# A two-layer hybrid trunk: the scan's products moved between turns, and the second norm's shift moved from GpSimd to VectorE

**Trace summary.** One profiled execution on the slowest core, in us unless ns is written; L12 is line 12 of the kernel. 1 busy time (PEld: TensorE's weight loads), 2 busy tenths in 40 slices (PEclk: granted clock), 3 DMA queues, 4 the chain that ended last, 5 costly groups with the idle time before them and its releaser, 6 DMA issues.

```text
span 1449.1 us, 34951 instructions; the slowest of 8 cores (1441.6 to 1449.1 us)
## 1 busy us (share of the span) xinstructions
PE 1267.7 (87%) x13032; PEld 789.0 (54%) x13116; DVE 865.7 (60%) x1534; ACT 697.9 (48%) x1350; POOL 414.1 (29%) x520
## 2 busy tenths in 40 slices
PE   3777899988799988999967879999887999889998
PEld 3444344565478877544433534346645878764443
DVE  1458588353855566545593859954455656663557
ACT  2469887545244443322234879955443444432220
POOL 1134111152545443200033530004344454421000
PEclk9899899999899999999988979999999999999999
DMA  9913666161000004566415234023400000155452
GB/s 189 198 34 46 74 73 88 20 88 16 15 3 17 18 3 74 89 101 87 56 20 84 55 39 69 1 33 45 60 1 16 17 4 18 33 87 77 70 87 117
DMA packets 83028, 80.59 MB, mean 56 GB/s; under 512 B 7856, under 2 KB 75568, under 8 KB 82864
## 3 DMA queue, kind: packets, MB, share of 16 engines
q0 software_dynamic: 62656, 58.04, 29.1%
q1 hardware_dynamic: 20208, 20.31, 4.6%
HBM read 125.62 MB, written 10.75 MB: 94 GB/s over the span
## 4 chain that ended last, share of the span: by engine, by line
PE 67%; DVE 11%; issue 7%; ACT 7%; DMA 4%; POOL 2%; SPq 0%; DVEq 0%; ACTq 0%; POOLq 0%
PE pp L913 9%; PE pp L818 5%; PE pp L495 5%; PE pp L824 5%; PE pp L904 4%; PE pp L592 4%; PE ps L629 3%; DMA x<-xin 3%; PE ps L913 3%; DVE arena L1325 3%; DVE arena L1333 2%; PE pp L680 2%; PE pp L662 2%; DVE scr L1543 2%; PE pp L505 2%
## 5 line engine op out<-in xcount | busy, mean ns | idle before, releaser
L1138 ACT ACTIVATE arena<-pp 128x1024 bf16<-128x1024 f32 x160 | 161.6, 1023 | 23.6 <-PE pp L592 17.1
L913 PE MATMUL pp<-hT,wr 128*128 128x512 bf16 x580 | 138.6, 379 | 0.6
L1325 DVE TENSOR_TENSOR arena<-pp,arena 128x512 f32<-128x512 f32 (+2 forms) x121 | 79.0, 653 | 90.0 <-ACT arena L1287 83.2
L1543 DVE RECIPROCAL scr<-ps 64x512 f32<-64x512 f32 x32 | 107.4, 3355 | 32.1 <-PE ps L629 31.6
L1287 ACT ACTIVATE arena<-pp 128x512 f32<-128x512 f32 x74 | 44.2, 597 | 150.3 <-PE pp L913 146.6
L592 PE MATMUL pp<-arena 100*128 100x512 bf16 x320 | 99.3, 394 | 9.3 <-ACT arena L1138 3.4
L1336 DVE TENSOR_REDUCE arena<-scr 128x8 f32<-128x768 f32 (+2 forms) x68 | 49.2, 743 | 79.0 <-ACT scr L1165 75.9
L629 PE MATMUL ps<-arena 128*128 128x512 bf16 x308 | 94.3, 386 | 1.6 <-issue 0.4
L913 PEld LDWEIGHTS pp<-hT,wr 128*128 128x128 bf16 x592 | 57.8, 98 | 69.4
L1895 POOL DMA_DIRECT2D wr<-w_in x32 | 28.8, 903 | 200.6 <-PE pp L904 94.9
L495 PE MATMUL pp<-hT,wr 128*128 128x512 bf16 x303 | 72.2, 394 | 6.2 <-ACT hT L1006 4.5
(11 more groups left out here) (364 smaller groups left out, 3113.6 us busy)
## 6 DMA issues: line engine op xcount, KB each, us to landing
wr<-w_in POOLq DMA_DIRECT2D x28, 1024.0 KB, 11.9
wm<-w_mod POOLq DMA_DIRECT2D x16, 512.0 KB, 7.5
wr<-w_br POOLq DMA_DIRECT2D x6, 1024.0 KB, 12.4
wr<-w_mod POOLq DMA_DIRECT2D x4, 1024.0 KB, 25.9
x<-xin SPq DMA_DIRECT2D x8, 512.0 KB, 27.4
wr<-w_o POOLq DMA_DIRECT2D x4, 1024.0 KB, 12.5
y<-x SPq DMA_DIRECT2D x8, 512.0 KB, 2.6
nckv<-arena SPq DMA_DIRECT2D x16, 128.0 KB, 1.7
```

The costliest lines, as they stand in the source:

```text
L913: x = pe.matmul(out=gl[:], lhsT=wgp[:, kc, (oc_ % 4) * 128:(oc_ % 4 + 1) * 128], rhs=hT[:, kc, hf * 512:(hf + 1) * 512], start=(kc == 0), ...
L1138: act.activation(out=PT[idx % 3], in_=SP2.tile("S", l, idx)[:], func=AF.Exp, scale=SC).then_inc(*act_attn.up(("PT", l, idx)))
L1325: return dve.tensor_tensor(out=out, in0=in0, in1=in1, op=op)
L1543: dve.reciprocal(out=rden[own], in_=po[ones]).then_inc(*dve_attn.up())
```

**Old kernel.**

| | before |
|---|---|
| median of 3 runs | 1449.55 us (1448.47 to 1450.01) |
| the profiled execution's own time | 1450.66 us |
| its span, slowest core | 1449.1 us |
| spans of the eight cores | 1441.6 to 1449.1 us |
| granted TensorE clock, mean of core 0 | 0.965 |
| PE, DVE, ACT, POOL busy | 87%, 60%, 48%, 29% |

**Task.**

```python
def _layer(x, mod, p, cache=None):
    shift, scale, gate = jnp.split(mod, 3, axis=-1)
    h = _rms(x, p['norm_g']) * (1 + scale) + shift
    proj = h @ p['w_in']
    ...
    y = jnp.sum(gates * yb, axis=2) @ p['w_o']
    x = x + gate * y

def _gdn_chunk(q, k, v, g, beta, s0):
    ...
    A = jnp.where(strict, jnp.einsum('nbhid,nbhjd->nbhij', kb, kc) * decay, 0.0)
    Tinv = lax.linalg.triangular_solve(A + eye, jnp.broadcast_to(eye, A.shape),
                                       left_side=True, lower=True, unit_diagonal=True)
    u = Tinv @ vb
    w = Tinv @ (kb * jnp.exp(gc)[..., None])

    def step(S, xs):
        qi, ki, ui, wi, gi, di = xs
        v_new = ui - wi @ S
        att = jnp.einsum('bhid,bhjd->bhij', qi, ki) * di
        o = (qi * jnp.exp(gi)[..., None]) @ S + att @ v_new
        gl = gi[..., -1:]
        S = S * jnp.exp(gl)[..., None] + jnp.einsum('bhcd,bhce->bhde', ki * jnp.exp(gl - gi)[..., None], v_new)
        return S, o
```

**Modification.** On TensorE the state's product (DS) moves from turn 5 to turn 7; the output product (O) of direction 0 follows it in the same turn (it was at turn 6), and that of direction 1 comes at turn 10 (it was at turn 8). VectorE takes the mask product M one turn later and the outputs two turns later; ScalarE takes the second exponential of the masks (Dn) one turn earlier, both from the second step on. At the join, VectorE scales and shifts each block itself with one buffer xs, GpSimd's loads of weights no longer have the shifts between them, and TensorE transposes a block one block earlier.

```diff
@@ -136,7 +136,7 @@
             signal("act_" + s) for s in ("mod", "norm", "a", "attn", "b", "c", "gdn", "merge"))
         dve_mod, dve_norm, dve_a, dve_attn, dve_b, dve_c, dve_gdn, dve_merge = (
             signal("dve_" + s) for s in ("mod", "norm", "a", "attn", "b", "c", "gdn", "merge"))
-        pool_a, pool_gdn, pool_b, pool_c, pool_norm = (signal("pool_" + s) for s in ("a", "gdn", "b", "c", "norm"))
+        pool_a, pool_gdn, pool_b, pool_c = (signal("pool_" + s) for s in ("a", "gdn", "b", "c"))
 
         d_const, d_tab, d_row, d_rowp, d_y = (signal("d_" + s, 16) for s in ("const", "tab", "row", "rowp", "y"))
         d_x = [signal("d_x%d" % i, 16) for i in range(8)]
@@ -343,7 +343,7 @@
         gsb = r.buf([2, 512])
         mtmp = r.buf([2, 512])
         g_row, s_row = r.buf([1024]), r.buf([1024])
-        xs = [r.buf([1024]) for _ in range(2)]
+        xs = r.buf([1024])
         hb = [x[:, 512:1024].bitcast(BF16) for x in (scr, scr2)]
 
 
@@ -477,7 +477,7 @@
 
             def norm_hT(tb):
                 ps = bank(TRB, ("hT", tb), act_norm, ("hT", 1, tb))
-                w.wait_ge(*pool_norm.at("hb", tb))
+                w.wait_ge(*dve_norm.at("hb", tb))
                 for kc in range(8):
                     x = pe.transpose(out=ps[:, kc * 128:(kc + 1) * 128], in_=hb[tb % 2][:, kc * 128:(kc + 1) * 128], identity=identb[:])
                 x.then_inc(*pe_norm.up(("hT", tb)))
@@ -854,16 +854,14 @@
                 for h in range(4):
                     x = pe.matmul(out=CB[d][:, h * 128:(h + 1) * 128], lhsT=Rb[s_ % 2][d][:, h, :], rhs=xv[d][:, h, :], start=True, stop=True)
                 x.then_inc(*pe_gdn.up(("U",) + k))
-                yield True
-                yield True
+                for _ in range(4):
+                    yield True
                 w.wait_ge(*pool_gdn.at(*("kp",) + k))
                 w.wait_ge(*dve_gdn.at(*("vn",) + k))
                 for h in range(4):
                     x = pe.matmul(out=CB[d][:, h * 128:(h + 1) * 128], lhsT=kp[s_ % 2][d][:, h, :], rhs=xv[d][:, h, :], start=True, stop=True)
                 x.then_inc(*pe_gdn.up(("DS",) + k))
-                yield True
-                if d == 1:
-                    yield True
+                for _ in range(3 * d):
                     yield True
                 if s_ or d:
                     e = (l, s_ - 1 + d, 1 - d)
@@ -948,10 +946,9 @@
                         for kc in range(8):
                             x = pe.matmul(out=ps[:], lhsT=mT[:, kc, tb * 128:(tb + 1) * 128], rhs=wo[:, kc, :], start=(kc == 0), stop=(kc == 7))
                         x.then_inc(*pe_merge.up(("y", l, tb, hh), ("used", l, ("wo", hh)), ("end", l)))
-                    if l == 0 and tb >= 3:
-                        norm_hT(tb - 3)
+                    if l == 0 and tb >= 2:
+                        norm_hT(tb - 2)
                 if l == 0:
-                    norm_hT(5)
                     silu_zT(1, "za", pe_a, act_a, (0,))
                     norm_hT(6)
                     norm_hT(7)
@@ -1208,7 +1205,8 @@
                     w.wait_ge(*dve_gdn.at("attT", l, s_ - 1, d))
                 act.activation(out=Dk[d], in_=v4(AB[d]), func=AF.Exp).then_inc(*act_gdn.up(("D",) + k))
                 yield True
-                yield True
+                if s_ == 0:
+                    yield True
                 w.wait_ge(*pe_gdn.at(*("Gs",) + k))
                 if s_ >= 1:
                     w.wait_ge(*pe_gdn.at("PT", l, s_ - 1, d))
@@ -1370,9 +1368,11 @@
 
             def norm_xs(tb):
                 norm_root(1, tb)
+                stt(xs, x32[:, tb, :], stat[:, 8 + tb:9 + tb], g_row, ALU.mult, ALU.mult).then_inc(*dve_norm.up(("xs", tb)))
+                w.wait_ge(*dve_norm.now())
                 if tb >= 2:
-                    w.wait_ge(*pool_norm.at("hb", tb - 2))
-                stt(xs[tb % 2], x32[:, tb, :], stat[:, 8 + tb:9 + tb], g_row, ALU.mult, ALU.mult).then_inc(*dve_norm.up(("xs", tb)))
+                    w.wait_ge(*pe_norm.at("hT", tb - 2))
+                tt(hb[tb % 2], xs, s_row, ALU.add).then_inc(*dve_norm.up(("hb", tb)))
 
             def mod_row(i):
                 w.wait_ge(*pe_norm.at("row", i))
@@ -1722,6 +1722,8 @@
                 tt(attT[s_ % 3][d], v4(AB[d]), Dk[d], ALU.mult).then_inc(*dve_gdn.up(("attT",) + k))
                 yield True
                 yield True
+                if s_:
+                    yield True
                 w.wait_ge(*pe_gdn.at(*("kk",) + k))
                 w.wait_ge(*act_gdn.at(*("Dn",) + k))
                 tt(Mf[d], v4(AB[d]), Mf[d], ALU.mult).then_inc(*dve_gdn.up(("M",) + k))
@@ -1773,8 +1775,7 @@
                 if s_ >= 1:
                     w.wait_ge(*act_gdn.at("Sb", l, s_, d))
                 tt(Sc[d], Sa[d], v4(CB[d]), ALU.add).then_inc(*dve_gdn.up(("S",) + k))
-                yield True
-                for _ in range(2 * d):
+                for _ in range(3 + 2 * d):
                     yield True
                 if s_ >= 4:
                     w.wait_ge(*pe_gdn.at(*("O",) + k))
@@ -2047,26 +2048,10 @@
                     w.wait_ge(*pe_mod.at("modh", *before))
                 pool.dma_start(out=wm[:], in_=w_mod[l][:, k * 256:(k + 1) * 256].rearrange("(k p) c -> p k c", p=128)).then_inc(*d_wm.up(("wm", l, k)))
 
-            def norm_hb(tb):
-                w.wait_ge(*dve_norm.at("xs", tb))
-                if tb >= 2:
-                    w.wait_ge(*pe_norm.at("hT", tb - 2))
-                pool.tensor_tensor(out=hb[tb % 2], in0=xs[tb % 2], in1=s_row, op=ALU.add).then_inc(*pool_norm.up(("hb", tb)))
-
             for k in range(4):
                 load(0, ("mod", k))
             for l in range(2):
-                if l:
-                    load(l, "za")
-                    load(l, "wA1")
-                    for tb in range(7):
-                        norm_hb(tb)
-                    load(l, "wA0")
-                    norm_hb(7)
-                    rest = ("wuq", ("wkv", 0), ("wkv", 1))
-                else:
-                    rest = ("za", "wA0", "wA1", "wuq", ("wkv", 0), ("wkv", 1))
-                for name in rest:
+                for name in ("za", "wA0", "wA1", "wuq", ("wkv", 0), ("wkv", 1)):
                     load(l, name)
                 w.wait_ge(*d_tab.at("tab", 0))
                 w.wait_ge(*act_norm.at("hT", l, 7))
```

**Predicted.** VectorE was taken to set the pace at the join, and TensorE to be nearly always busy in the scan. 1449.55 - 4 (join) - 0.2 gave about 1445.3 us, 8 in 10 within 1441.3 to 1448.7.

**After the run.** Run time stayed within half a per cent, down by 0.42%.

| | before | after |
|---|---|---|
| median of 5 runs each, taken side by side | 1449.55 us (1447.50 to 1450.01) | 1443.21 us (1441.58 to 1445.55) |
| ratio after to before | | 0.9958, 95% interval 0.9945 to 0.9972 |
| profiled execution's own time | 1450.66 us | 1443.21 us |
| mean span of the eight cores in it | 1444.7 us | 1437.9 us |

The kernel is faster by 0.42%, 6.3 us.

The account below looks back on a forecast made before the run.

Parts of the forecast that it names:

- VectorE's lost 1.7 us a block: Join: add into x takes 2.39 us beside GpSimd's shift, 0.69 without; moving the shift shortens a block about 0.3 us.
- The order of the transposes: Join: TensorE transposes block 5 one block earlier, so z's half product starts near 756.5 us, not 760.35, ending near 765.
- The join's 4 us: Join of the layers: the last copy ends near 768 us instead of 772.1, 4 us saved, all on the path.
- The scans at zero: Scan steps: +0.15 to +0.3 us at the third first-kind product, -0.15 to -0.25 elsewhere; about zero a step.
- The way to slower: Scans: engine order blocks ScalarE or VectorE 0.5 us a step, 8 us, less the join's 4: 1453.5 us; slower 0.07.

**Why the prediction was right on the time, and where its steps were off.**

The prediction was 1445.3 us, 1441.3 to 1448.7, and faster; measured were 1443.21 us, inside that range. The main cause of the gain is the join of the layers: the stretch from the first y product to the second layer's attention projection fell from 66.0 to 61.0 us, and it fell to 61.1 us when only the join was changed and both scans were left as they were. That is 5.0 of the 6.8 us by which the mean span of the cores fell. In whole times the join by itself is less sharp: median 1446.40 us against 1449.22 for the kernel before, and 3.3 us less in the mean span of the dies at full clock.

**VectorE's lost 1.7 us a block: right.** The prediction read from the trace that the second add into x takes 2.39 us beside GpSimd's shift and 0.69 us without one, and it priced the shift on VectorE at 1.28 us and a block at 0.3 us less. Measured: all adds at 0.69 us, the shift 1.23 us, and 5.85 us from one block's add to the next (749.16 to 755.01 us) where it was 6.22 us (751.34 to 757.56 us). That is 0.37 us a block. Which operations suffer is seen in the timeline before, core 0 (it also has the wait of TensorE that the next point is about):

```profile
...
756.77 0.68 DVE L1325 TENSOR_TENSOR arena<-pp,gate_bc 128x512 f32<-128x512 f32 x1
...
759.54 1.01 PE L482 MATMUL psb<-identb,scr 128*128 128x128 bf16 x8 [5.61 <-POOL scr L2054]
...
763.27 2.35 POOL L2054 TENSOR_TENSOR scr<-arena 128x1024 bf16<-128x1024 f32 x1 [3.88 <-DVE arena L1333]
763.57 3.14 DVE L1333 SCALAR_TENSOR_TENSOR arena<-x,stat,arena 128x1024 f32<-128x1024 f32 x1 [0.17 <-DVE stat L1362]
```

The product that reads PSUM (pp) and one SBUF tensor took 0.68 us although a GpSimd shift began at 757.06 us, inside it; it had begun 0.29 us ahead of that shift, so it alone does not tell the kind of operation from the order in which the two began. The add of two SBUF tensors that began at 757.56 us, inside the shift, took 2.39 us, and the scaled copy, which reads two SBUF tensors, took 3.14 us instead of 1.28. The Trainium skill, SBUF — State Buffer, section "Who interferes with whom", states that a VectorE instruction with two SBUF inputs contends with a GpSimd instruction that reads SBUF, and that one with a single SBUF input does not; the trace agrees with both, the second on this one product.

**The order of the transposes: the right sign for the wrong reason.** The prediction said that block 5 is transposed one block earlier and that the z product therefore starts 3.85 us sooner and still takes some 8.5 us. The start did move, by 3.3 us (44.7 to 41.4 us behind the first y product), but the order has hardly a part in that: with VectorE's shift and TensorE's old order it moved to 41.7 us, with the new order and GpSimd's shift only to 44.3 us. What the order changes is the clock. Before, TensorE did its last y products early and then stood idle 5.61 us ahead of block 5's transposes (the row at 759.54 us above), with 1.07 us of work between 752 and 760 us. The granted clock before, core 0 (the columns are the stretch, its length, busy us and instructions of PE, PEld, DVE, ACT and POOL, then the clock, the DMA share and GB/s):

```profile
core 0: us, PE busy (x) PEld busy (x) DVE busy (x) ACT busy (x) POOL busy (x), PEclk, DMA share, GB/s
752.00:760.00 8.00, 1.07 (x13) 0.95 (x14) 7.46 (x7) 2.25 (x4) 3.52 (x2) 0.74 0.00 1
760.00:762.00 2.00, 2.00 (x10) 0.94 (x8) 1.68 (x4) 0.31 (x1) 0.00 (x0) 0.50 0.00 0
```

and after, core 3:

```profile
core 3: us, PE busy (x) PEld busy (x) DVE busy (x) ACT busy (x) POOL busy (x), PEclk, DMA share, GB/s
748.00:753.00 5.00, 3.21 (x18) 1.35 (x16) 4.51 (x7) 2.25 (x4) 1.37 (x2) 1.00 0.00 0
753.00:760.00 7.00, 7.00 (x40) 3.35 (x39) 6.31 (x9) 2.25 (x4) 2.23 (x4) 1.00 0.87 98
```

With the clock at 0.50, which is 1.2 GHz, in its first part, the half product of z took 7.8 to 9.5 us in the eight cores (8.7 on average); at 1.00, 2.4 GHz, throughout, it took 6.9 us in all of them. With TensorE's old order and VectorE's shift it took 8.0 to 9.3 us behind 5.24 us of idleness; with the new order and GpSimd's shift 6.9 us in seven of eight cores. In that last kernel the clock still fell in four of these seven, but during the y products ahead of the transposes, and it had risen again when the z product began. The Trainium skill, TensorE: Matmul & The Clock Gate, section "What's actually happening", states that the array falls to 1.2 GHz when it has been idle and returns to 2.4 GHz under work; the runs here agree.

**The join's 4 us: too small by 1 us.** The prediction had the last copy into hT end some 4 us sooner. It ended 52.0 us behind the first y product in all eight cores, where it had been 56.2 to 57.8 us, 5.1 us sooner on average. The term that was missed is this clock: the z product began 3.3 us sooner, not 3.85, and took 1.8 us less on average, which the prediction had left as it was. VectorE's shift alone gave 3.6 us, the order alone 1.1, both 5.0.

**The scans at zero: sign unproved, steps better than said.** The prediction expected about zero in a step. Of the products of the first kind (the first of the two in each round of the matrix inversion) it let the fourth lose its wait of 0.15 us, which it did, and put 0.15 to 0.3 us ahead of the third, where ScalarE's copy would queue behind two exponentials. Measured were 0.15 us, and the exponentials are not what it waits for: with the change they start at 491.24 and 491.73 us, the TensorE product (L824) that the copy reads ends at 492.14, and the copy starts at 492.24. With only the products moved the exponentials stand behind the copies, and the wait is 0.15 us as well. What the earlier exponential gives is another thing: it no longer holds up the q-k products behind it, which take 0.62 us instead of 0.76 in the step that was read. The gain needs both moves: with only the products moved, the six steps took 135.2 and 134.8 us, no less than before; with only the masks moved 134.7 and 134.6; with both 133.9 and 133.8. The prediction had no term for what the exponential's move frees. It also missed the seventh step, where TensorE had waited 0.9 us for VectorE's add of the outputs, and it missed that the tail gives some back: the last output product comes later, and from the seventh step's end to the y products there are 0.5 us more in the first layer and 1.3 in the second. What in the tail costs this was not isolated; the granted clock is part of it, since in the second layer's tail it was at 0.50 for 6.4 us on average after and 3.4 before. In sum the first layer from scan to y products took 322.5 us before and 320.5 after, the second 317.6 and 317.5.

**The way to slower did not come:** no engine was blocked for 0.5 us a step.

**Still open.** With the scans changed alone the kernel's median was 1463.45 us, and even the dies at full clock had a mean span of 1444.0 us, against 1443.2 before, although the steps of both scans were shorter there. With the join changed alone it was 1439.9 us, and with both 1437.7. So the scans' change went with 2.2 us less beside the join's and with 0.8 us more by itself, a difference that is hardly clear of the scatter between dies. The profiled execution with the scans changed alone shows where it was longer: from the scans' first steps to the y products it was 2 us shorter in the first layer, as with the whole change, but the second layer's attention, convolution and chunk MLP, whose instructions the change leaves alone, took 316.6 to 318.1 us in five of the six cores that never fell to 0.81, and 314.2 in the sixth, where the mean before was 314.2. The clock was at 0.50 for 30 to 34 us of it in those five and for 20 us in the sixth. Whether the scans' change has a part in that clock, and in how often it falls to 0.81, stays open; only the join's share of the gain is shown.

**What to carry to other kernels.**

When two engines share a chain, look at what the lighter one's operation does to the other's: an operation of 2.3 us moved off GpSimd cost VectorE 1.2 us and gave it back 1.7. Work that TensorE could do early can be worth more as a filler between two waits: behind 5.2 to 5.6 us of idleness the next product ran at half clock in its first part. Here the new order alone was worth 1.1 us, and 1.3 us beside the moved shift, with no product removed. And moves that look independent can need each other: two rearrangements that gave about nothing each gave 1.0 us a scan together.

**What the runs showed of the hardware that was not expected.**

Where sixteen products of 3.6 us stood decided the granted clock of what followed: with TensorE idle for 5.2 to 5.6 us ahead of the transposes, the half product of z behind them took 7.8 to 9.5 us in all sixteen cores read; with at most 2.2 us of idleness ahead it took 6.9 us in 23 of 24. The seventh step of the scan came in distinct lengths in otherwise equal cores, 26.5 or 28.0 us before and 25.5, 26.9 or 28.1 after. They go with the time for which the clock was at 0.50 in that step: none, 3.4 or 6.8 us after, none or 3.4 us before. Before, in core 0 (28 us), the granted clock fell to 0.60 in the 4 us behind the step's wait of 2.7 us, in core 5 (26.5 us) it stayed at 1.00.
